# The Hyena long convolutions of the trunk layer: 256-point transforms split by token parity

### Which function is being tuned?

```python
def hyena_filters(L, ...):
    ...
    h_circ = jnp.concatenate([h_fwd, jnp.zeros((1, HY_ORDER, HY_WIDTH), f32), h_bwd[1:][::-1]], axis=0)
    return jnp.fft.rfft(h_circ, axis=0)

def fft_long_conv(z, h_freq):
    L = z.shape[1]
    zf = jnp.fft.rfft(z.astype(jnp.float32), n=2 * L, axis=1)
    y = jnp.fft.irfft(zf * h_freq[None], n=2 * L, axis=1)[:, :L]
    return y.astype(z.dtype)

def hyena_mixer(u, ...):
    ...
    v, x1, x2 = jnp.split(u, HY_ORDER + 1, axis=-1)
    hf = hyena_filters(L, w1, b1, w2, b2, w3)
    z = x1 * (fft_long_conv(v, hf[:, 0]) + d_bias[0] * v)
    z = x2 * (fft_long_conv(z, hf[:, 1]) + d_bias[1] * z)
    return z
```

### Which lines change?

Every 256-point transform takes the even tokens and the odd tokens apart, each into 128 frequencies. The sum and the difference of the two are the lower half and the mirrored upper half. VectorE forms them, multiplies both halves, and forms their sum and difference again for the way back, which gives even and odd tokens from 128 frequencies each. The frequency in the middle goes in row 0, apart. Tokens are turned, and written back, with a stride of two. The filters' rows are in the order of parity from the start. The work is also put in another order: on TensorE the first projections and the second inverse, on VectorE the scans of the gated recurrence (cut in `scans` and `gated_scans`), on ScalarE the square root and a copy of the odd spectrum; four decay operations go from VectorE to GpSimd. The constants are loaded in two pieces, around 384 columns of padding.

TensorE:

```diff
             def filter_spectra():
-                for u in range(3):
-                    for r in range(2):
-                        ...
+                for u, r in ((0, 0), (0, 1), (1, 0), (2, 0), (1, 1), (2, 1)):
+                    o = claim(pe, ("fd", u, r))
+                    fill(dft(o[:, :], u, r, lambda j: (FS, FD)[r][:, j, :]), ("fd", u, r))
-                for g, js in enumerate(((0,), (1, 2))):
+                for g in range(2):
                     o = claim(pe, ("fn", g))
-                    for j in js:
-                        last = mm(o[0:1, :], C("alt"), FS[:, j, :], start=(j == js[0]), stop=(j == js[-1]))
+                    fill(mm(o[0:1, :], C("alt"), FS[:, g, :], start=True, stop=True), ("fn", g))
...
                 if u == 0:
                     return mm(o, C("dft_ctx")[:, part * P:part * P + P], rhs(0), start=True, stop=True)
-                for tt in range(2):
-                    a = (tt * 2 + u - 1) * 2 * P + part * P
-                    last = mm(o, C("dft_lat")[:, a:a + P], rhs(1 + tt), start=(tt == 0), stop=(tt == 1))
-                return last
+                a = ((u - 1) * 2 + part) * P
+                return mm(o, C("dft_lat")[:, a:a + P], rhs(u), start=True, stop=True)
...
-                    for u in range(2):
+                    for par in range(2):
                         for r in range(2):
-                            a = (u * 2 + r) * LAT
-                            last = mm(o[:, CTX:TOK], Y[:, 1 + u, r, tile(t)], C("idft_lat")[:, a:a + LAT],
-                                      start=(u == 0 and r == 0), stop=(u == 1 and r == 1))
+                            a = (par * 2 + r) * P
+                            last = mm(o[:, tile(1 + par)], M1[:, par, r, tile(t)], C("idft_lat")[:, a:a + P],
+                                      start=(r == 0), stop=(r == 1))
...
-            proj_rows(4, (0, 1))
+            proj_rows(4, range(NT))
             level(0)
-            proj_rows(4, (2,))
-            level(1)
...
-            ada(8)
-            inverse(1)
-            ada_post(8)
...
             for h in range(4):
+                if h == 2:
+                    ada(8)
+                    inverse(1)
+                    ada_post(8)
```

VectorE:

```diff
-            for n in range(2):
-                for u in range(3):
-                    ...
+            def filtered(n):
+                o = take(dve, ("V", n, 0))
+                ...
+                even, odd = (take(dve, ("V", n, u)).rearrange("p (r c) -> p r c", r=2) for u in (1, 2))
+                lat = XY[:, 1:3]
+                dve.wait_ge(s["odd"], n + 1)
+                v.tensor_tensor(lat[:, 0], even, M2[:, 1], ALU.add)
+                link(v.tensor_tensor(lat[:, 1], even, M2[:, 1], ALU.subtract))
+                v.tensor_tensor(M1, lat, HF[:, 1:3, 0, n, :].unsqueeze(2).to_broadcast([P, 2, 2, HYC]), ALU.mult)
+                link(v.tensor_tensor(M2, lat, HF[:, 1:3, 1, n, :].unsqueeze(2).to_broadcast([P, 2, 2, HYC]), ALU.mult))
+                v.tensor_tensor(lat[:, :, 0], M1[:, :, 0], M2[:, :, 1], ALU.subtract)
+                link(v.tensor_tensor(lat[:, :, 1], M1[:, :, 1], M2[:, :, 0], ALU.add))
+                v.tensor_tensor(M1[:, 0], lat[:, 0], lat[:, 1], ALU.add)
+                link(v.tensor_tensor(M1[:, 1], lat[:, 0], lat[:, 1], ALU.subtract))
+                mid = M2[0:1]
+                for p, part in enumerate((even, odd)):
+                    last = v.tensor_tensor(mid[:, p], part[0:1, 1].unsqueeze(1).to_broadcast([1, 2, HYC]),
+                                           HNY[0:1, n, 2 - p:4 - p, :], ALU.mult)
+                    if p == 0:
+                        give(last, ("V", n, 1))
+                link(last)
+                give(v.tensor_tensor(M1[0:1, :, 1], mid[:, 0], mid[:, 1], ALU.add), ("V", n, 2))
...
+            filtered(0)
+            modrow_out(5)
+            convolved(0)
+            rotated()
+            scans()
+            modrow_out(7)
+            filtered(1)
             ...
+            scored((0, 1))
+            modrow_out(8)
+            gated_scans()
+            convolved(1)
+            scored((2, 3))
```

ScalarE:

```diff
-            act.wait_ge(s["rg_b2"], 1)
-            a(RB, RB, ACT.Sqrt, scale=-1.0).then_inc(s["rg_b"], 1)
+            pairs_out(3)
             for t in range(2):
                 o = take(act, ("hm", t))
                 give(a(HM[:, t, :], o[:, 0:TOK], ACT.Copy), ("hm", t))
-            pairs_out(2)
-            pairs_out(3)
...
             vt_out(0)
+            odd_out(0)
+            act.wait_ge(s["rg_b2"], 1)
+            a(RB, RB, ACT.Sqrt, scale=-1.0).then_inc(s["rg_b"], 1)
```

More of the change, by code:

```diff
@@ L47 @@
 PADW = 390
+PAD = 384
 RUN = PADW - 3
@@ L110, in shape_constants @@
     re, im, ire, iim = dft(LAT)
[L111 to L115, removed]
+    there, back = [], []
+    for par in range(2):
+        t = np.arange(par, LAT, 2)
+        mid = np.cos(np.pi * t / 2) if par == 0 else -np.sin(np.pi * t / 2)
+        a, b = im[par::2, 0:P].copy(), iim[0:P, par::2].copy()
+        a[:, 0] = mid
+        b[0] = mid / LAT
+        there += [re[par::2, 0:P], a]
+        back += [ire[0:P, par::2], b]
+    put("dft_lat", np.concatenate(there, 1))
+    put("idft_lat", np.concatenate(back, 1))
     put("alt", np.cos(np.pi * p)[:, None])
@@ L130, in shape_constants @@
     put("mask_b", (s >= q).astype(float))
+    reset = np.ones((P, TOK))
+    reset[:, ::P] = 0.0
+    put("reset", reset)
+    put("pad", np.zeros((P, PAD)))
     put("count", np.tile(np.arange(257)[None], (P, 1)))
@@ L148, in shape_constants @@
         wins.append(np.exp(-tn[:, None] * deltas[None]))
+        if L == LAT:
+            by_parity = np.concatenate([np.arange(0, L, 2), np.arange(1, L, 2)])
+            zs[-1], wins[-1] = zs[-1][by_parity], wins[-1][by_parity]
     z = np.concatenate(zs, 0).T
@@ L238, in backbone_step @@
         HF = mb("HF", [P, 3, 2, 2, HYC])
-        HNY = mb("HNY", [1, 2, 2, HYC])
+        HNY = mb("HNY", [1, 2, 4, HYC])
         HGS = mb("HGS", [P, 2, 2, 2, P])
@@ L251, in t_at @@
             return T[:, a:a + n]
+        HODD = XC[:, :, 0:HYC]
         w1 = U[:, 0, 0:64]
@@ L279, in backbone_step @@
         VT = t_at(6192, 768).rearrange("p (j c) -> p j c", j=NT)
-        Y = t_at(0, 1536).rearrange("p (u r c) -> p u r c", u=3, r=2)
-        M1 = t_at(1536, 1024).rearrange("p (i n) -> p i n", i=2)
-        M2 = t_at(2560, 1024).rearrange("p (i n) -> p i n", i=2)
+        XY = TMH[:, :, :].rearrange("p j (r c) -> p j r c", r=2)
+        M1, M2 = (G1[:, i, :].rearrange("p (u r c) -> p u r c", u=2, r=2) for i in range(2))
+        MZ = G1[:, 1, 0:2 * TOK].rearrange("p (t n) -> p t n", t=2)
         ZT = t_at(6960, 768).rearrange("p (t n) -> p t n", t=2)
@@ L322, in backbone_step @@
         spent = cols["dft_ctx"][0]
-        assert cols["mask_b"][0] + P - spent >= (KT - 1) * CW
+        assert cols["pad"][0] + PAD - spent >= (KT - 1) * CW
         third_gate = [const[:, spent + k * CW:spent + k * CW + CW] for k in range(KT - 1)] + [GX[:, 0, :]]
@@ L383, in backbone_step @@
             "o_htr", "o_down", "o_silu", "o_y",
-            "act_step", "bd_ready", "first_in", "const_in", "w3_in", "dec", "down_done", "dve_step", "ei", "fin_in0", "fin_in1", "fin_in2", "fin_w",
+            "act_step", "bd_ready", "first_in", "const_in", "w3_in", "odd", "down_done", "dve_step", "ei", "fin_in0", "fin_in1", "fin_in2", "fin_w",
             "fin_out", "fin_ready", "fin_sq", "norm_var", "norm_rstd", "frs_sqrt", "frs_eps", "fs_ready", "fsq_ready",
@@ L554, in dft @@
                     return mm(o, C("dft_ctx")[:, part * P:part * P + P], rhs(0), start=True, stop=True)
[L555 to L558 removed]
+                a = ((u - 1) * 2 + part) * P
+                return mm(o, C("dft_lat")[:, a:a + P], rhs(u), start=True, stop=True)
             def filter_spectra():
[L562 removed]
+                pe.wait_ge(s["const_in"], 32)
                 pe.wait_ge(s["fs_ready"], 1)
[L564 to L568 removed]
+                for u, r in ((0, 0), (0, 1), (1, 0), (2, 0), (1, 1), (2, 1)):
+                    o = claim(pe, ("fd", u, r))
+                    fill(dft(o[:, :], u, r, lambda j: (FS, FD)[r][:, j, :]), ("fd", u, r))
+                for g in range(2):
                     o = claim(pe, ("fn", g))
[L570 to L572 removed]
+                    fill(mm(o[0:1, :], C("alt"), FS[:, g, :], start=True, stop=True), ("fn", g))
             def proj_T(n, tiles=range(4)):
@@ L623, in level @@
                                 fill(last, ("lev2", lev, par))
-            proj_rows(4, (0, 1))
+            proj_rows(4, range(NT))
             level(0)
-            proj_rows(4, (2,))
-            level(1)
             for k, i in enumerate((2, 3, 0, 1)):
                 proj_T(1, (i,))
[L631 to L636, removed]
+                level(1 + k)
+            for i in range(3):
+                proj_T(0, (i,))
+                level(5 + i)
+            proj_T(0, (3,))
             pe.wait_ge(s["hg_qk"], 2)
@@ L647, in _ @@
```

(159 more changed lines are left out.)

3 lines of the change are left out of this document (removed).

### What does the profiler show before the change?

The page is one execution under the profiler, slowest core; times in us unless marked ns, Lnnn a source line. Parts: engine busy times, 40 slices in busy tenths (PEclk is TensorE's granted clock), DMA queues, the critical chain, the costliest instruction groups (busy, mean ns, idle before and its releaser), DMA issues.

```text
span 599.5 us, 13213 instructions
## 1 busy us (share of the span) xinstructions
PE 550.2 (92%) x5727; PEld 372.1 (62%) x5727; DVE 255.2 (43%) x552; ACT 141.6 (24%) x268; POOL 62.7 (10%) x93
## 2 busy tenths in 40 slices
PE   2699999999999999999998899999999988999982
PEld 0375553566666666694457789998876755565430
DVE  3554557888773687442055850011201110111155
ACT  1430543422313860110027011110011100021022
POOL 2049000000001200002001010100001000000301
PEclk9989999999999999999999999999999999899997
DMA  8999940032131366599669979999999999999952
GB/s 245 392 373 405 375 156 21 21 120 72 69 141 66 118 249 212 197 350 328 216 253 406 396 237 379 412 420 405 427 417 421 421 423 420 427 424 430 417 237 107
DMA packets 49117, 173.96 MB, mean 290 GB/s; under 512 B 6466, under 2 KB 8769, under 8 KB 42657
## 3 DMA queue, kind: packets, MB, share of 16 engines
q1 hardware_dynamic: 36760, 149.14, 64.4%
q0 software_dynamic: 5584, 17.04, 7.6%
q10 hardware_dynamic: 6713, 6.90, 3.4%
HBM read 160.60 MB, written 12.46 MB: 289 GB/s over the span
## 4 chain that ended last, share of the span: by engine, by line
PE 67%; DMA 18%; DVE 6%; SPq 3%; ACT 2%; issue 2%; POOL 1%; DVEq 0%; ACTq 0%; POOLq 0%
PE psum L580 15%; PE psum L942 10%; DMA slot<-in_w_gate 10%; PE psum L589 7%; PE psum L832 5%; PE psum L934 5%; PE psum L931 3%; DMA slot<-in_w_ada 3%; PE psum L494 3%; PE psum L557 2%; PE psum L618 2%; DMA xe<-y_rows,rows 2%; PE psum L839 2%; DMA xe<-h_rows,lst 2%; DMA y_rows<-ye 2%
## 5 line engine op out<-in xcount | busy, mean ns | idle before, releaser
L580 PE MATMUL psum<-hT,slot 128*128 128x384 f32 x304 | 101.0, 489 | 0.0
L580 PEld LDWEIGHTS psum<-hT,slot 128*128 128x128 f32 x304 | 56.9, 190 | 38.2
L942 PE MATMUL psum<-slot,xeTa 128*32 128x256 f32 x1152 | 67.4, 387 | 4.7 <-DMA slot<-in_w_gate 4.1
L942 PEld LDWEIGHTS psum<-slot,xeTa 128*32 128x32 f32 x1152 | 43.6, 112 | 26.6 <-issue 6.9
L589 PE MATMUL psum<-slot,hT 128*128 128x512 f32 x96 | 42.2, 594 | 0.0
L2494 DVE COPY heT<-psum 128x256 f32<-128x256 f32 (+1 forms) x16 | 7.3, 458 | 70.2 <-PE psum L961 70.2
L1750 ACT ACTIVATE he<-psum 128x256 f32<-128x256 f32 (+1 forms) x16 | 6.6, 411 | 119.7 <-PE psum L942 91.3
L934 PE MATMUL psum<-slot,xeTa 128*32 128x128 f32 x288 | 32.7, 273 | 0.0
L2512 DVE COPY ye<-psum 128x256 f32<-128x256 f32 (+1 forms) x14 | 6.5, 463 | 61.5 <-PE psum L942 38.7
L931 PE MATMUL psum<-slot,xeTa 128*32 128x384 f32 x288 | 32.3, 487 | 0.3 <-issue 0.3
L1448 POOL DMA_INDIRECT xe<-h_rows,lst x15 | 14.2, 948 | 175.5 <-PE psum L950 103.7
(11 more groups left out here) (501 smaller groups left out, 929.8 us busy)
## 6 DMA issues: line engine op xcount, KB each, us to landing
slot<-in_w_ada SPq DMA_DIRECT2D x12, 2048.0 KB, 10.2
slot<-in_w_gate SPq DMA_DIRECT2D x12, 2048.0 KB, 19.1
slot<-in_w_up SPq DMA_DIRECT2D x12, 2048.0 KB, 22.0
slot<-in_w_down SPq DMA_DIRECT2D x11, 2048.0 KB, 17.9
slot<-in_w_in SPq DMA_DIRECT2D x7, 2048.0 KB, 15.2
const<-in_w_gate SPq DMA_DIRECT2D x4, 1792.0 KB
y_rows<-T POOLq DMA_DIRECT2D x11, 384.0 KB, 16.3
slot<-in_w_out SPq DMA_DIRECT2D x2, 2048.0 KB, 10.1
```

The lines of the kernel that those rows point to most:

```text
L580: last = mm(o[:, 0:TOK], w[:, kt, tile(i)], hT[:, kt, :], start=(kt == 0), stop=(kt == KT - 1))
L942: last = mm(psum[32 * c:32 * c + 32, bank, 0:HALF], x(k, c % 2), w(k, c // 2), start=(k == 0), stop=(k == terms - 1), tile_position=(0, 32 ...
```

### How fast was the old version?

| | us |
|---|---|
| median of 3 runs | 602.87 (601.48 to 608.45) |
| profiled execution, own time | 601.41 |
| its span in the trace | 599.5 |
| TensorE busy | 550.2 (92%) |
| VectorE busy | 255.2 (43%) |
| ScalarE busy | 141.6 (24%) |
| TensorE's waits from 80 to 320 us, all together | 1.2 for ScalarE's copies of the turned tokens (L554), 0.7 at L839 |

### What was expected?

TensorE, hardly ever waiting from 80 to 320 us, was taken to bound the kernel: 11.1 us removed there, less waits for VectorE of around 1 and about 2 us, net about 8, giving 595.0 us, between 590.5 and 600.0.

### What happened to the run time?

Change in run time: -1.3%.

| | before | after |
|---|---|---|
| median of the runs, us | 603.36 (601.48 to 608.45, 4 runs) | 595.63 (593.58 to 600.38, 4 runs) |
| ratio after to before | | 0.987 (95% interval 0.9825 to 0.9916) |
| profiled execution, own time, us | 601.41 | 594.21 |
| its span, us | 599.5 | 592.0 |
| TensorE busy, us | 550.2 | 538.0 |

A forecast was written before the change was run, and what follows sets the result against it.

The forecast's parts named there:

- 11.1 us less work: TensorE, 80 to 320 us: filters' transforms 3.4 less, Nyquist rows 0.9, data transforms 3.4, inverse pieces 3.4.
- The first wait: First convolution: TensorE covers VectorE's 10.7 us with about 10.6 us of work, so may wait around 1 us.
- The second wait: Second convolution: TensorE waits about 2 us, behind VectorE's rotation and scans and a bank released late.
- The late bank: Second convolution: the modulation ahead of the inverse needs a bank that VectorE's products release late; part of about 2 us.
- The early stage: Before the convolutions: it keeps pace, as the extra filter sums fill gaps of VectorE; no loss.
- The gain went through to the end: Experts' weight stream, which sets the end, should start earlier by the same amount as leaves TensorE.
- the strongest way to a slower kernel: Second convolution: VectorE's longer row delays inverse and output projection's weights over 11 us, about 606 us; slower by over 1%: 0.07.

### Why was the prediction right?

The kernel became 7.7 us faster, 603.36 to 595.63 us (ratio 0.987, interval 0.9825 to 0.9916); 595.0 us was forecast, between 590.5 and 600.0. More than 1% was given a chance of 0.64; the measured 1.3% is that by its middle, while its interval reaches down to 0.8%.

**The main cause: TensorE does 11.1 us less work in a stretch where it had hardly ever waited.** The prediction took this from the chain of waits, by halving the durations of the products concerned. After the change the filters' transforms take 3.43 us (6.87 before) and their Nyquist rows 1.81 (2.67), the two transforms of data 1.73 (3.45) each, the four inverse pieces 0.9 (1.74) each. With every removed pass issued again, and the new order and layout kept, the kernel took 604.0 us, 1.0024 of the kernel before (0.9991 to 1.0057). So the work taken off TensorE is the whole gain; the new order, the layout and VectorE's longer work together bring none. The order matters for keeping the gain all the same, as the moved scans show below.

**The first wait came out as forecast, but in part by luck.** The prediction counted 10.7 us of VectorE's work from the first spectrum to the inverse, against 10.6 us of TensorE's work to cover it. These two give a wait of 0.1 us; that it would be around 1 us was said without a term for the rest. Both counts were right: VectorE took 10.8 us (207.54 to 218.34), and TensorE's cover, from the end of the prompt's transform to the end of the modulation, was 10.6 us (206.95 to 217.54). TensorE waited 1.04 us since VectorE began 0.6 us after the first spectrum was there, still busy with the gated recurrence and a row of the modulation, and since 0.25 us passed between its last product and TensorE's start. At 0.68 us for 512 and 1.23 for 1024 elements the count could be made from rows of the kernel before. The Trainium skill, "VectorE: DVE Perf Modes", section on the TRN2 errata, gives (N + 151) / 0.96 ns for an fp32 addition of two tensors, 691 ns at N = 512; with that the trace agrees: its additions and subtractions of 512 take 0.68 to 0.69 us.

**The second wait was near in size (about 2 us forecast, 2.76 measured), but the reason given was only half right, so this too is in part luck.** The prediction blamed the rotation and the scans that now stand ahead of VectorE's products, and a bank that those products release late. The late bank is hardly a cause: with the bank released earlier TensorE waited 2.31 us at the inverse in place of 2.76 at the modulation. The row of VectorE's work is one, though the rotation and the scans took 11.8 us (225.19 to 236.95) and not about 14; but the scans' place in it is not what costs, for with the scans moved behind the products the wait there was gone and came back as 5.26 us at a later spot. From 221.6 to 256.3 us VectorE has no gap, so there it sets the pace, and the other order that was tried opened gaps in its row: with the scans moved it idled 2.26 us. And 1.7 us of the wait come from something the prediction missed altogether: GpSimd, which took over four operations of the decays, runs them while VectorE does two gate products, which then take 2.77 us where the same two took 1.03 at this place before the change. With GpSimd's four operations left out they took 1.03 us, and the wait fell to 1.01. So VectorE's row alone, which is what the prediction named, is worth 1.0 us of wait and not 2.

**The early stage kept pace**, as said: VectorE was done with the filters' sample spectra at 93.2 us (93.0 before), and TensorE waited for nothing there.

**The gain went through to the end.** By rows of the trace, 11.1 us of passes, plus 0.6 (the wait for ScalarE's copies ahead of the first transform of data fell from 1.2 to 0.6 us), less 1.0 and 2.8 of new waits, less 0.3 by which the filters began later in this execution, make 7.6 us. The output projection starts 6.9 us earlier (263.08 against 269.98). Of the missing 0.7, 0.25 is a short wait of a small product of the modulation for VectorE's last row, and 0.27 lies in the score products that stood in one piece of 2.00 us and now stand in two, around the second inverse, of 1.13 and 1.14 us; the last 0.2 is not assigned to any row. The 0.6 of gain and the losses beside the two waits were in no term of the forecast, and cancel in part. The span is 7.5 us shorter: the loads of the experts' weights, which wait for results of the mixers, moved forward with them (the first was issued at 269.83 us, 276.72 before). The 0.6 us between 6.9 and 7.5 is small against the spread of the runs, and its source was not looked for.

**What the prediction held to be the strongest way to a slower kernel**, VectorE's row of work delaying the output projection, did not happen, but it is near: with only the scans in another place the kernel took 602.28 us (0.9976 of before, interval 0.9934 to 1.0017), and the gain was all but gone.

### What carries over to other kernels?

Where one engine works without a gap, count what leaves it from its rows, and then count the other engines' longer answers against the work that is left to cover them: here 11.1 us removed became 7.7. Once two engines are equally long over a stretch, moving work of the second around moves the wait and can make it longer (2.76 us became 5.26 here); shorten that work, or look for what slows it, such as a third engine at work at that moment. Before moving work to an idle engine, look at what runs beside it there.

### What did the runs show of the hardware that was not expected?

- **GpSimd at work beside it slowed VectorE.** Two products with both operands in SBUF took 2.77 us beside GpSimd's four operations (1.08, 1.08, 1.33 and 0.95 us), 1.03 without them. Whether GpSimd was slowed too no run shows. The Trainium skill, "SBUF — State Buffer", section "Who interferes with whom", says that a VectorE instruction with two SBUF inputs contends with a GpSimd instruction that reads SBUF; as far as VectorE is concerned these runs agree.
- **A wait can cost more than its length.** After 5.26 us without a product, TensorE's granted clock was 0.55 over the next 11 us (259 to 270), and the same work ahead of the output projection took 11.0 us against 6.3, which made the projection 4.7 us later on top of the wait. After a wait of 2.31 us in the kernel with the bank released earlier the clock was 0.66 over 249 to 254 us, while in the changed kernel the clock stayed at 1.00 after one of 2.76 us. So the length of the wait alone doesn't tell whether the clock falls. Busy time by stretch, first of the kernel with the bank released earlier, then of the changed kernel (the granted clock is the third number from the end, before the share of DMA and GB/s):

```profile
249.00:254.00 5.00, 5.00 (x32) 4.93 (x32) 4.81 (x13) 0.18 (x1) 0.00 (x0) 0.66 1.06 391
```

```profile
247.00:252.00 5.00, 5.00 (x92) 4.78 (x86) 4.81 (x12) 0.18 (x1) 0.00 (x0) 1.00 0.91 297
```
